# Two of the first norm's four modulation pieces summed on TensorE as rows in a two-layer hybrid decoder trunk

### What does this kernel compute?

```python
c_act = jax.nn.silu(c)                              # (1, 1024)
mod = c_act @ ada_w[i] + ada_b[i]                   # ada_w[i]: (1024, 6144)
sh1, sc1, g1, sh2, sc2, g2 = jnp.split(mod, 6, axis=-1)
h = rmsnorm(x, norm_g[i, 0]) * (1.0 + sc1[:, None]) + sh1[:, None]
proj = h @ w_in[i]                                  # (256, 1024) @ (1024, 3592)
# ... differential attention with a T5 bias, mLSTM, output projection,
x = x + g1[:, None] * rmsnorm(y, norm_g[i, 1])
# ... then a SwiGLU (layer 0) or a top-2-of-8 expert SwiGLU (layer 1)
```

### What does the change do?

TensorE sums pieces 0 and 2: a column of silu(c) is the stationary operand and the loaded tile the moving one, so that a row of 512 values accumulates in PSUM over the four quarters. ScalarE copies the row to SBUF, and four matmuls with one row turn it to columns. VectorE sums pieces 1 and 3 only. The tiles of a pair of pieces alternate in the load order, and the first quarter of the input projection is loaded and split before the last of them. Buffers used by TensorE are counted in `row_used`. The other two early splits now alternate with the blocks of `split_turned`. The bias rows are computed after the modulation columns and copied after `split_turned`.

```diff
 def plan():
-    for n in range(4):
+    for n in PE_SUMS:                     # (0, 2)
         for q in range(4):
+            if (n, q) == (2, 3):
+                yield ("in", 0, 0), 0
             yield ("ada", 0, n), q
+            yield ("ada", 0, n + 1), q
...
+            if l == 0 and s == 0:
+                continue
...
 # sync
-                    sync.wait_ge(sem("raw_used"), r - RAW + 1)
+                    before_it = PLAN[r - RAW]
+                    sync.wait_ge(sem(given_by(before_it[0])), USED_AT[before_it] + 1)
...
 # scalar: split_turned(..., beside) calls beside(b) after each of its four blocks
-            act.wait_ge(sem("bias_rows"), 1)
-            nc.scalar.activation(brows, PS[:, 4:8, 0:384], ACT.Copy).then_inc(sem("bias_rows_copied"), 1)
             act.wait_ge(sem("cols_turned"), 1)
...
-            ahead(("in", 0, 0))
-            split_turned(lambda k: modA[:, 0, k:k + 1], lambda k: modcol[:, k:k + 1], FRONT, ("ada_taken", 4))
+            def keep_row(m):
+                act.wait_ge(sem("row_used"), 4 * m + 4)
+                nc.scalar.activation(ada_row(m), PS[0:1, 6 + m, :], ACT.Copy).then_inc(sem("rows_kept"), 1)
+
+            keep_row(0)
+            plan_quarter(("in", 0, 0), 0)
+            keep_row(1)
+            split_turned(lambda k: modA[:, 0, k:k + 1], lambda k: modcol[:, k:k + 1], FRONT, ("ada_taken", 4),
+                         lambda b: plan_quarter(("in", 0, 0), b + 1) if b < AHEAD - 1 else None)
+            act.wait_ge(sem("bias_rows"), 1)
+            nc.scalar.activation(brows, PS[:, 4:8, 0:384], ACT.Copy).then_inc(sem("bias_rows_copied"), 1)
             mixer(0)
...
 # vector
-            for n in range(4):
+            for n in (1, 3):
                 for q in range(4):
+                    if (n, q) == (3, 3):
+                        plan_quarter(("in", 0, 0), 0)
                     ada_sum(0, n, q)
-                if n == 0:
+                if n == 1:
+                    for i in range(NT):
+                        normalise(i)
                     relative_bias()
                     lambda_sums()
-                    for i in range(NT):
-                        normalise(i)
...
-            ahead(("in", 0, 0))
-            split_turned()
+            split_turned(lambda b: plan_quarter(("in", 0, 0), b + 1) if b < AHEAD - 1 else None)
...
 # tensor
             def beside(l, s):
                 if s == 3:
+                    if l == 0:
+                        pe.wait_ge(sem("bias_rows_copied"), 1)
                     small_rows(l, PS[0:2 * H, 7, 0:S])
...
+            def sum_row(m):
+                n = PE_SUMS[m]
+                for q in range(4):
+                    r = RAW_AT[("ada", 0, n), q]
+                    pe.wait_ge(sem(f"raw_loaded{r % RAW}"), 16 * (r // RAW + 1))
+                    v = raw_slot(r, False)
+                    for j in range(2):
+                        k = 2 * q + j
+                        ins = mm(PS[0:1, 6 + m, :], cact[:, k:k + 1], v[:, j, :], k == 0, k == KT - 1)
+                    ins.then_inc(sem("row_used"), 1)
+
+            def row_columns(m):
+                pe.wait_ge(sem("rows_kept"), m + 1)
+                n = PE_SUMS[m]
+                for j in range(4):
+                    ins = mm(PS[:, 5, 4 * n + j:4 * n + j + 1], ada_row(m)[:, j * P:(j + 1) * P], ones[0:1, 0:1])
+                ins.then_inc(sem("ada_summed"), 1)
+
+            pe.wait_ge(sem("cact_ready"), 1)
+            sum_row(0)
             pe.wait_ge(sem("tables_loaded"), 16)
-            pe.wait_ge(sem("relb_ready"), 1)
-            for h in range(H):
-                ins = mm(PS[:, 4 + h, 0:384], relb[:, h, :], onehot)
-            ins.then_inc(sem("bias_rows"), 1)
-            turn("xn_ready", (1, 2), FRONT)
             pe.wait_ge(sem("rows_loaded"), 16 * 6)
-            pe.wait_ge(sem("bias_rows_copied"), 1)
             for t, n in ((0, 128), (1, 112), (2, 10)):
                 ins = nc.tensor.transpose(PS[:, 4, t * P:t * P + n], tabs[0:n, t, :], ident[0:n, 0:n])
             ins.then_inc(sem("cols_turned"), 1)
-            for n in range(4):
-                ada_reduce(n).then_inc(sem("ada_summed"), 1)
+            turn("xn_ready", (1, 2), FRONT)
+            ada_reduce(1).then_inc(sem("ada_summed"), 1)
+            row_columns(0)
+            sum_row(1)
+            ada_reduce(3).then_inc(sem("ada_summed"), 1)
+            row_columns(1)
+
+            pe.wait_ge(sem("relb_ready"), 1)
+            pe.wait_ge(sem("cols_ready"), 1)
+            for h in (0, 2, 3, 1):
+                if h == 1:
+                    pe.wait_ge(sem("ada_taken"), 4)
+                ins = mm(PS[:, 4 + h, 0:384], relb[:, h, :], onehot)
+            ins.then_inc(sem("bias_rows"), 1)
             mixer(0)
```

More of the change, by code:

```diff
@@ L113 @@
 LATE_ROWS_1 = [(4, 4, 0, 1, 3), (5, 5, 0, 1, 4), (10, 6, 2, 3, 5), (11, 6, 2, 3, 10)]
+PE_SUMS = (0, 2)
 def plan():
-    for n in range(4):
+    for n in PE_SUMS:
         for q in range(4):
+            if (n, q) == (2, 3):
+                yield ("in", 0, 0), 0
             yield ("ada", 0, n), q
+            yield ("ada", 0, n + 1), q
     for l in range(L):
         for s in range(4 * len(W_IN)):
+            if l == 0 and s == 0:
+                continue
             if l == 0 and 0 <= s - AHEAD < len(ADA_BESIDE):
@@ L137, with given_by @@
 PLAN = list(plan())
-RAW_AT, SPLIT_AT = {}, {}
+RAW_AT, USED_AT, SPLIT_AT = {}, {}, {}
+_given = {"raw_used": 0, "row_used": 0}
+def given_by(p):
+    return "row_used" if p[0] == "ada" and p[1] == 0 and p[2] in PE_SUMS else "raw_used"
 for _p, _q in PLAN:
     RAW_AT[_p, _q] = len(RAW_AT)
+    USED_AT[_p, _q] = _given[given_by(_p)]
+    _given[given_by(_p)] += 1
     if _p[0] != "ada":
@@ L143 @@
 RAW_MOE, SPLIT_MOE = len(RAW_AT), len(SPLIT_AT)
+USED_MOE = _given["raw_used"]
 def shape_constants():
@@ L347, in raw @@
                 if self.e is None:
-                    return RAW_AT[("ffn", 0, q // 4), q % 4] + 1
-                return self._v(RAW_MOE + q + 1, PASS_Q)
+                    return USED_AT[("ffn", 0, q // 4), q % 4] + 1
+                return self._v(USED_MOE + q + 1, PASS_Q)
             def moe_loaded(self, q):
@@ L396, in early_acc, with ada_row @@
             return acc0[n % 4] if n < 5 else acc9 if n == 9 else acc56[:, n - 5, :]
+        def ada_row(m):
+            return early_acc(PE_SUMS[m])[0:1, :]
         def gw_load(eng, n):
@@ L424, in moe_round @@
             def moe_round(r):
-                base = RAW_MOE + r * NE * PASS_Q
+                base = USED_MOE + r * NE * PASS_Q
                 for q in range(MOE_RAW):
                     if r == 0 and q < RAW:
-                        free = RAW_MOE - (RAW_MOE - 1 - q) % RAW
+                        free = USED_MOE - (RAW_MOE - 1 - q) % RAW
                     elif r == 0:
@@ L433, in moe_round @@
                             sync.wait_ge(sem("hT_lo_done"), TURNS)
-                        free = RAW_MOE
+                        free = USED_MOE
                     else:
@@ L608, in split_mixed, with split_turned @@
                     ins.then_inc(sem("hT_hi_done"), 1)
-            def split_turned(scale, bias, banks, taken=None):
+            def split_turned(scale, bias, banks, taken=None, beside=None):
                 if taken is not None:
@@ L626, in split_turned @@
                                          ACT.Copy).then_inc(sem("hT_hi_done"), 1)
+                    if beside is not None:
+                        beside(b)
             act.wait_ge(sem("c_loaded"), 16)
@@ L965, in _, with split_turned @@
             turns = [0]
-            def split_turned():
+            def split_turned(beside=None):
                 for b in range(4):
@@ L1005, in ada_sum @@
                 ins.then_inc(sem("raw_used"), 1)
-                dve.wait_ge(sem("raw_used"), r + 1)
+                dve.wait_ge(sem("raw_used"), USED_AT[("ada", l, n), q] + 1)
             def gate_row(l, n, bank, g, gain):
@@ L1561, in ada_reduce @@
             def ada_reduce(n):
-                pe.wait_ge(sem("raw_used"), RAW_AT[("ada", 0, n), 3] + 1)
+                pe.wait_ge(sem("raw_used"), USED_AT[("ada", 0, n), 3] + 1)
                 acc = early_acc(n)
@@ L1750, in mixer @@
                     w = SPLIT_AT[("in", l, n), q]
-                    pe.wait_ge(sem("raw_used"), RAW_AT[("in", l, n), q] + 1)
+                    pe.wait_ge(sem("raw_used"), USED_AT[("in", l, n), q] + 1)
                     if n == 0:
@@ L1761, in mixer @@
                 for n, q in OUT_FIRST:
-                    pe.wait_ge(sem("raw_used"), RAW_AT[("out", l, n), q] + 1)
+                    pe.wait_ge(sem("raw_used"), USED_AT[("out", l, n), q] + 1)
                     half_ready(q)
@@ L1849, in _ @@
                     hidden_quarter(dense, q, i)
-            pe.wait_ge(sem("raw_used"), RAW_AT[("ada", *LATE_ADA[-1]), 3] + 1)
+            pe.wait_ge(sem("raw_used"), USED_AT[("ada", *LATE_ADA[-1]), 3] + 1)
```

### What did one profiled run look like?

The page is one execution under the profiler, slowest core; times in us unless marked ns, Lnnn a source line. Parts: engine busy times, 40 slices in busy tenths (PEclk is TensorE's granted clock), DMA queues, the critical chain, the costliest instruction groups (busy, mean ns, idle before and its releaser), DMA issues.

```text
span 1621.1 us, 22851 instructions
## 1 busy us (share of the span) xinstructions
PE 1519.3 (94%) x7293; PEld 1263.4 (78%) x7293; DVE 1351.9 (83%) x1573; ACT 1121.8 (69%) x1395; POOL 33.7 (2%) x47
## 2 busy tenths in 40 slices
PE   3888889999999995999999999999999999999996
PEld 2777777888788874888888888887887887888884
DVE  6898677888766754998988988988988998999996
ACT  3565554444455745888888888888888888888874
POOL 1000000000000001000000000000000000001000
PEclk8899989999989996999999999999999999999998
DMA  9986388999835434999999999999999999999990
GB/s 348 383 284 197 102 292 287 334 330 327 286 90 171 141 95 174 367 378 373 383 375 366 390 370 376 382 369 378 374 379 375 377 376 371 382 359 375 396 347 28
DMA packets 226595, 506.00 MB, mean 312 GB/s; under 512 B 16962, under 2 KB 17220, under 8 KB 226532
## 3 DMA queue, kind: packets, MB, share of 16 engines
q1 hardware_dynamic: 219360, 485.55, 83.2%
q0 software_dynamic: 4224, 13.75, 2.4%
q10 hardware_dynamic: 2948, 5.90, 0.9%
HBM read 498.05 MB, written 7.09 MB: 312 GB/s over the span
## 4 chain that ended last, share of the span: by engine, by line
PE 80%; DVE 11%; ACT 5%; issue 3%; DMA 1%; ACTq 0%; SPq 0%; DVEq 0%
PE PS L1512 25%; PE PS L1514 24%; PE PS L1513 24%; PE PS L1517 3%; DVE w_lo L942 3%; PE PS L1823 2%; ACT w_hi L552 2%; DVE area L1002 1%; DVE grow L1002 1%; DMA raw<-in_ada_w 1%; DVE area L1044 1%; ACT xn L572 1%; DVE area L1089 0%; DVE xs L1092 0%; ACT L802 0%
## 5 line engine op out<-in xcount | busy, mean ns | idle before, releaser
L942 DVE TENSOR_TENSOR w_lo<-raw,w_hi 128x1024 fp32r<-128x1024 f32 x604 | 721.6, 1223 | 135.7 <-ACT w_hi L552 118.7
L552 ACT ACTIVATE w_hi<-raw 128x1024 fp32r<-128x1024 f32 x604 | 629.1, 1058 | 242.3 <-PE PS L1514 231.1
L1512 PE MATMUL PS<-w_hi,hT_hi 128*128 128x512 f32 x1280 | 510.3, 399 | 26.3 <-DVE area L1044 8.1
L1514 PE MATMUL PS<-w_hi,hT_lo 128*128 128x512 f32 x1280 | 503.2, 393 | 0.0
L1513 PE MATMUL PS<-w_lo,hT_hi 128*128 128x512 f32 x1280 | 502.9, 393 | 0.0
L1512 PEld LDWEIGHTS PS<-w_hi,hT_hi 128*128 128x128 f32 x1280 | 243.2, 190 | 84.7 <-issue 14.2
L1514 PEld LDWEIGHTS PS<-w_hi,hT_lo 128*128 128x128 f32 x1280 | 243.0, 190 | 51.9
L942 DVE TENSOR_TENSOR w_lo<-area,w_hi 128x1024 fp32r<-128x1024 f32 x224 | 266.0, 1222 | 20.7 <-ACT w_hi L552 15.7
L1513 PEld LDWEIGHTS PS<-w_lo,hT_hi 128*128 128x128 f32 x1280 | 243.6, 190 | 49.3 <-issue 0.2
L552 ACT ACTIVATE w_hi<-area 128x1024 fp32r<-128x1024 f32 x224 | 233.2, 1060 | 33.6 <-PE PS L1514 33.4
L1512 PE MATMUL PS<-w_hi,sT_hi 128*128 128x512 f32 x560 | 222.6, 397 | 0.9 <-DVE sT_lo L1269 0.9
(11 more groups left out here) (228 smaller groups left out, 1016.0 us busy)
## 6 DMA issues: line engine op xcount, KB each, us to landing
raw<-in_moe_w SPq DMA_DIRECT2D x448, 512.0 KB, 5.5
area<-in_moe_w SPq DMA_DIRECT2D x224, 512.0 KB, 5.5
raw<-in_ada_w SPq DMA_DIRECT2D x96, 512.0 KB, 5.8
raw<-in_ffn_w SPq DMA_DIRECT2D x84, 512.0 KB, 5.2
raw<-in_w_in SPq DMA_DIRECT2D x56, 512.0 KB, 5.3
raw<-in_w_out SPq DMA_DIRECT2D x16, 512.0 KB, 3.5
ye_rows_dram<-area ACTq DMA_DIRECT2D x8, 512.0 KB, 5.8
grow<-in_ada_b POOLq DMA_DIRECT2D x4, 512.0 KB, 7.7
```

The costliest lines, as they stand in the source:

```text
L552: nc.scalar.activation(w_hi[:, w % SPLIT, :], src, ACT.Copy).then_inc(sem("hi_ready"), 1)
L942: nc.vector.tensor_tensor(w_lo[:, w % SPLIT, :], src, w_hi[:, w % SPLIT, :], ALU.subtract).then_inc(sem("raw_used"), 1)
L1512: nc.tensor.matmul(dst, a_hi, b_hi, start=start, stop=False, skip_group_check=True)
L1514: return nc.tensor.matmul(dst, a_lo, b_hi, start=False, stop=stop, skip_group_check=True)
```

### What were the times without the change?

| what | value |
|---|---|
| median of 3 runs | 1618.66 us (1616.34 to 1620.33) |
| profiled execution, its own time | 1622.88 us |
| its span in the profile | 1621.1 us |
| TensorE matmul busy | 1519.3 us (94%) |
| VectorE busy | 1351.9 us (83%) |
| ScalarE busy | 1121.8 us (69%) |
| mean granted TensorE clock | 0.966 |
| DMA over the span | 506.00 MB, 312 GB/s |

### What did the forecast say?

The start was taken as bound by VectorE's sums and, close behind, the loads. A 2 to 4 us front gain against the late gate rows' delay summed to minus 2 to plus 2, about 0: 1618.5 us, range 1614.5 to 1622.5.

### Did it help?

About level: a run takes 0.27% more time than it did.

| | before | with the change |
|---|---|---|
| median | 1618.87 us (1616.34 to 1623.41, 9 runs) | 1624.46 us (1621.02 to 1625.81, 9 runs) |
| profiled execution, its own time | 1622.88 us | 1624.46 us |
| its span | 1621.1 us | 1622.7 us |
| matmul busy | 1519.3 us | 1531.2 us |
| VectorE busy | 1351.9 us | 1340.6 us |

The ratio is 1.0027, 95% interval 1.0015 to 1.0038: the change costs about 4.4 us (2.4 to 6.2); the two medians lie 5.6 us apart. VectorE's busy time fell by 11.3 us and TensorE's rose by 11.9 us, and the kernel is slower. The profiled execution of the kernel before is 4.0 us slower than its median, that of the changed kernel is at its median, so the two traces together show less than the times do.

A forecast was written before the change was run, and what follows sets the result against it.

The forecast's parts named there:

- The front by itself gains 2 to 4 us: At the start, modulation columns at about 39 us and first product at about 44, each 2 us earlier; gain 2 to 4.
- The size of TensorE's matmuls: TensorE's new sums at the start: sixteen matmuls of 512 columns, about 1.8 us for two, half at the full clock.
- The bias matmuls may keep the clock up: Bias matmuls ahead of the first product may keep TensorE's clock up, worth up to 2 us more.
- The store behind the late copy holds up the gate's loads in GpSimd's queue: Bias copy out at 49.5 us, store about 8, loads 2.1 to issue, gate rows 8.6 or more to land: 69 to 70.
- VectorE's delay of 1 to 2 us stays, less some idle time: From the gate row to about 140 us VectorE is nearly always busy, so its 1 to 2 us delay mostly stays.
- Nothing at the end of the program: The prediction gave no term for the program's end, so no gain or loss there entered its sum.
- The strongest way to slower, sums at the low clock: TensorE sums at the low clock, columns come late; everything behind moves 3 us, gate row 5: 1623.9 us; slower 0.09.

### Why was the prediction wrong?

The prediction was 1618.5 us, range 1614.5 to 1622.5, chances mostly on no difference; measured were 1624.46 us, slower by 0.27% (0.15% to 0.38%).

The main cause: the bias rows are now copied at 46.7 us instead of 24.0, their store sits ahead of the first gate row's loads in GpSimd's queue, and VectorE waits 5.80 us for those loads, until 70.45 us. With the two loads alone put ahead of the store the kernel took 1617.27 us, and the ratio to before fell from 1.0027 to 0.9988, 6.3 us. A second, smaller part: VectorE's program is 23 instructions shorter, and its jump over the unused second expert round, far from the change, takes 3.05 instead of 0.64 us. With 23 small unused memsets added at its start the jump took 0.64 us again and the ratio was 1.0018, 1.5 us less but with overlapping intervals; with both edits it was 0.9977.

Point by point:

- *The front by itself gains 2 to 4 us: modulation columns at 39, first product at 44.* Right, slightly low: columns at 37.99 instead of 40.88, first product at 43.54 instead of 46.48. With the two loads put ahead and the memsets added, the kernel was 3.7 us under the one before (1.3 to 6.2). The size of TensorE's matmuls was right as well, 1.8 us for 512 columns and half of it at the full clock: two took 3.57 us at the start, eight took 7.03 us later, 0.88 us each, at a granted clock of 1.00 (2.4 GHz).
- *The bias matmuls may keep the clock up, worth up to 2 us more.* It did not come: TensorE had nothing to do for 2.9 us ahead of the first product, and the granted clock from 42 to 48 us was 0.50, as before (0.50). The gain was 2.9 us at the columns and 2.3 us at VectorE's fifth split of a quarter, near 55 us.
- *The store behind the late copy holds up the gate's loads in GpSimd's queue; they land at 69 to 70.* The wait was seen rightly, its end half a microsecond early: the gate row was taken at 70.45. The second load took 10.6 us to land, where the forecast had 8.6 "or more".
- *VectorE's delay of 1 to 2 us stays, less some idle time; sum minus 2 to plus 2.* This step failed. The delay against the kernel before was 2.5 us, and the wait ends when the loads land, so VectorE's 3.4 us of lead at the copy of the forget rows could not be set against it: that lead was spent in the wait. A sum that reached down to minus 2 in effect counted it again. Of the 2.5 us about 1.2 were given back by 173 us (1.35 left at VectorE's 33rd split of a quarter), but measured against the kernel with the loads ahead the whole wait reached the end: 6.2 us at the gate row, 6.75 us at the last add of the experts' rows, 6.3 us in the times.
- *Nothing at the end of the program.* Missed: the sum had no term for it, and in the trace the jump is 2.4 us longer. By the times the account is: with both put right 3.7 us under the kernel before, 6.3 to 6.6 us lost by the wait, 1.5 to 1.8 us lost by the jump, together the 4.4 us measured (2.4 to 6.2). The last of these is not clear of noise.
- *The strongest way to slower, sums at the low clock.* It named nearly the right time, 1623.9 us, for a reason that did not occur: the columns came earlier, not later. That it lies near the measured time is luck.

What stays open: with only the bias part of the change in the kernel before, the gate row came 3.9 us late and the time rose by 1.3 us alone (-1.0 to 3.6), so how much of such a delay reaches the end is not settled for every case. Open too is where single microseconds go between 173 us and the end. The profiled execution of the kernel before was 4.0 us slower than its median, and from VectorE's 33rd split to the last add of the experts' rows each of the other five traces gained on it, by 2.2 to 7.2 us. Behind 200 us the traces of single executions differ by stretches of the half clock that come at other times in each (mean granted clock from 200 to 660 us 0.93 before, 0.95 with only the bias part of the change). One trace of each kernel cannot place 1 or 2 us there, and a delay read at 173 us plus a longer jump is no sum for the whole kernel.

### What carries over to other kernels?

When a small transfer moves later, list everything that is issued behind it in the same queue, and date each landing against its first use; a wait for a landing sets a floor, and a gain ahead of it counts only as far as it brings that landing forward, so add delays from that floor and not from the gain. Order a queue by when its data are needed, not by when they become possible: two loads moved ahead of one store took 6.3 us off this kernel, from 4.4 us over the one before to 1.9 us under it (4.0 under to 0.2 over). Look at the end of the program too when an engine's instruction count changes ahead of a jump, and compare the idle time around each branch in both traces.

### What did the runs show of the hardware?

- A branch had a price that changed with the number of instructions ahead of it. Over six traces VectorE's branch over the same untaken block took 0.64 us in four (before, late bias, both kernels with memsets) and 3.05 and 2.87 us in the two whose VectorE program is 23 instructions shorter, and in both long gaps a packet moved on the instruction queue q14; in the four short ones none did, while on the instruction queue q8 a packet was under way in all six. The Trainium skill, Runtime: NRT & Kernel Launch, section Instruction fetch mechanics, says that a taken branch to a page outside the two that the engine holds forces a fetch of that page before execution goes on. These traces are in line with it, with 2.2 to 2.4 us as the price; whose instructions the packet carried, and which page border was crossed, no trace here shows.
- Loads that share the DMA engines with a saturated weight stream (share 1.04 to 1.05) landed later when queued behind other loads of the same queue: the same 512 KB (the second gate load) took 8.1 to 8.6 us in the three kernels that issued it at 38.7 to 42.2 us, clear of the bias loads, and 10.0 to 10.6 us in the three that issued it at 59.1 to 61.4 us, right behind the four bias loads.
- At the start of the program the clock row of the profile is not to be read. The first record of the granted clock lies at 28.0 us in the trace of the kernel before and at 17.2 us with the change; ahead of it the view prints 1.00 with no record behind it. TensorE's own records tell the rate: before the change the eight records of 384 columns from 18.49 us took 5.45 us, 0.68 us each, and with it the first four of 512 columns took 3.57 us, 0.89 us each, while sixteen of 512 columns from 28.86 us took 7.03 us, 0.44 us each, at a recorded clock of 1.00 (2.4 GHz). The early ones ran at half the rate, that of the lower level (1.2 GHz).
